# First attention of a hybrid encoder trunk: the orientation of the probability-times-value product, and where its outputs are divided and turned

**Profiler page.** One profiled execution on the slowest core, in us unless ns is written; L12 is line 12 of the kernel. 1 busy time (PEld: TensorE's weight loads), 2 busy tenths in 40 slices (PEclk: granted clock), 3 DMA queues, 4 the chain that ended last, 5 costly groups with the idle time before them and its releaser, 6 DMA issues. The chain is left out here.

```text
span 2563.6 us, 34417 instructions
## 1 busy us (share of the span) xinstructions
PE 2321.3 (91%) x11448; PEld 1751.2 (68%) x11448; DVE 1871.2 (73%) x2487; ACT 1548.6 (60%) x2036; POOL 287.0 (11%) x260
## 2 busy tenths in 40 slices
PE   7899989779999999939999999998967999999992
PEld 6666658557777777627788888876855777777771
DVE  5775582679898898958566676556367988989885
ACT  5554461448778777735555665546145777877772
POOL 0000020012122111030000000003001221211102
PEclk9999999879999999969999999999988999999996
DMA  3113021479999999952000000001147999999995
GB/s 124 26 34 121 25 66 44 172 253 401 396 395 404 396 394 403 382 177 92 25 25 25 25 25 8 17 25 66 44 173 276 396 399 394 400 394 396 402 368 217
DMA packets 132045, 538.52 MB, mean 210 GB/s; under 512 B 25776, under 2 KB 54576, under 8 KB 82832
## 3 DMA queue, kind: packets, MB, share of 16 engines
q1 hardware_dynamic: 113040, 470.67, 48.1%
q0 software_dynamic: 18944, 67.12, 7.5%
HBM read 487.54 MB, written 50.20 MB: 210 GB/s over the span
## 5 line engine op out<-in xcount | busy, mean ns | idle before, releaser
L1645 DVE TENSOR_TENSOR m_lo_gate<-m_raw_gate,m_hi_gate 128x2048 fp32r<-128x2048 f32 x132 | 298.7, 2290 | 80.7 <-ACT m_hi_gate L1640 79.8
L1645 DVE TENSOR_TENSOR m_lo_up<-shared,m_hi_up 128x2048 fp32r<-128x2048 f32 x128 | 292.2, 2284 | 5.5 <-ACT m_hi_up L1640 5.1
L1645 DVE TENSOR_TENSOR m_lo_down<-m_raw_down,m_hi_down 128x2048 fp32r<-128x2048 f32 x124 | 279.9, 2282 | 9.6 <-ACT m_hi_down L1640 9.6
L1640 ACT CAST m_hi_down<-m_raw_down 128x2048 fp32r<-128x2048 f32 x124 | 236.2, 1907 | 51.0 <-DMA m_raw_down<-in_moe_w_down_dram 48.9
L1640 ACT CAST m_hi_gate<-m_raw_gate 128x2048 fp32r<-128x2048 f32 x132 | 247.3, 1907 | 23.4 <-DMA m_raw_gate<-in_moe_w_gate_dram 23.3
L1640 ACT CAST m_hi_up<-shared 128x2048 fp32r<-128x2048 f32 x128 | 244.5, 1912 | 20.9 <-DMA shared<-in_moe_w_up_dram 19.9
L1761 PE MATMUL m_G<-m_hi_gate,m_x_hi 128*96 128x512 f32 x512 | 205.9, 402 | 11.3 <-DVE m_x_lo L1871 11.3
L1761 PE MATMUL m_U<-m_hi_up,m_x_hi 128*96 128x512 f32 x512 | 205.2, 401 | 0.0
L1762 PE MATMUL m_G<-m_hi_gate,m_x_lo 128*96 128x512 f32 x512 | 204.5, 399 | 0.0
L1763 PE MATMUL m_G<-m_lo_gate,m_x_hi 128*96 128x512 f32 x512 | 203.3, 397 | 0.0
L1762 PE MATMUL m_U<-m_hi_up,m_x_lo 128*96 128x512 f32 x512 | 201.9, 394 | 0.0
(11 more groups left out here) (384 smaller groups left out, 4899.1 us busy)
## 6 DMA issues: line engine op xcount, KB each, us to landing
m_raw_gate<-in_moe_w_gate_dram SPq DMA_DIRECT2D x128, 1024.0 KB, 11.3
shared<-in_moe_w_up_dram SPq DMA_DIRECT2D x128, 1024.0 KB, 12.7
m_raw_down<-in_moe_w_down_dram SPq DMA_DIRECT2D x124, 1024.0 KB, 11.9
out_rows<-m_y POOLq DMA_DIRECT2D x64, 384.0 KB, 7.9
a1n_rows<-in_diff_w_qkv_dram SPq DMA_DIRECT2D x21, 512.0 KB, 5.6
out_rows<-a0n_gain SPq DMA_DIRECT2D x1, 8064.0 KB, 37.4
x_res<-in_x_dram SPq DMA_DIRECT2D x4, 1024.0 KB, 9.7
a0n_rows<-in_swa_w_o_dram SPq DMA_DIRECT2D x8, 512.0 KB, 3.3
```

Of the source, the lines that this page charges most:

```text
L1640: act.copy(self.hi[w][:, cut], self.raw[w][:, cut]).then_inc(self.hi_done[w], 1)
L1645: eng.tensor_tensor(self.lo[w][:, cut], self.raw[w][:, cut], self.hi[w][:, cut].bitcast(F32), ALU.subtract)\
```

**Old kernel.**

| what | value |
|---|---|
| median of 3 runs | 2561.88 us (2559.78 to 2565.21) |
| the profiled execution's own time | 2565.62 us |
| its span in the profile | 2563.6 us |
| TensorE (PE) busy | 2321.3 us, 91% |
| VectorE (DVE) busy | 1871.2 us, 73% |
| ScalarE (ACT) busy | 1548.6 us, 60% |
| TensorE busy in 200 to 270 us, inside the first attention | 63.98 of 70 us |
| VectorE busy in the same stretch | 42.73 us |
| ScalarE busy in the same stretch | 33.40 us |
| granted TensorE clock in the same stretch | 0.98 of full speed |

**Reference program.**

```python
def windowed_gqa_attention(h, w_qkv, w_o, sink):      # 1024 tokens, 16 query heads, 4 key/value heads of 64
    ...
    def block(args):                                  # 128 queries against up to 384 keys
        ...
        logits = jnp.einsum('bqkgd,bskd->bkgqs', qi, kb).astype(jnp.float32)
        logits = logits - slopes * dist.astype(jnp.float32)
        logits = jnp.where(valid, logits, -jnp.inf)
        m = jnp.maximum(jnp.max(logits, axis=-1, keepdims=True), sink_l)
        p = jnp.exp(logits - m)
        denom = jnp.sum(p, axis=-1, keepdims=True) + jnp.exp(sink_l - m)
        probs = (p / denom).astype(vb.dtype)
        return jnp.einsum('bkgqs,bskd->bqkgd', probs, vb)
    out = lax.map(block, (qb, jnp.arange(nb)))
    out = out.transpose(1, 0, 2, 3, 4, 5).reshape(b, s, SWA_HEADS * HEAD_DIM)
    return out @ w_o
```

**Patch.** The four heads' turned probabilities stand still and v moves, 64 columns at a time, so a tile takes four matmuls with a query per row of the output. v is held once instead of twice. The probabilities stay undivided; the output is multiplied by the inverse sum when VectorE takes it out of PSUM. The output, now with a query per partition, is turned by TensorE ahead of the output projection, and the high and low parts are made from the turned banks. The turn of the first output tile stands ahead of the last block's product.

```diff
@@ storage @@
-        v_rows = sb("a0_v_rows", [P, NT, 2, HEAD], F32)
+        v_rows = sb("a0_v_rows", [P, NT, HEAD], F32)
-        oT = t.x[:, :, :].rearrange("p a (k n) -> p a k n", k=KD)
+        o_rows = t.x[:, :, :].rearrange("p a (g n) -> p a g n", g=KV)
+        turned_o = lambda tt: S[:, 2:4, :] if tt == 0 else TB
@@ ScalarE @@
+                def o_high(tt):
+                    for b in range(2):
+                        act.wait_ge(o_turned, 2 * tt + b + 1)
+                        if tt >= 2:
+                            act.wait_ge(out_proj.done, tt - 1)
+                        act.copy(out_proj.o_hi[:, tt % 2, b * HALF:(b + 1) * HALF], turned_o(tt)[:, b, :])\
+                           .then_inc(out_proj.o_hi_done, 1)
...
                             out_proj.high_weights(act, i)
+                            if i == NT - 1:
+                                o_high(0)
...
-                for tt in range(NT):
-                    act.wait_ge(oT_ready, (KV - 1) * NT + tt + 1)
-                    if tt >= 2:
-                        act.wait_ge(out_proj.done, tt - 1)
-                    for b in range(2):
-                        act.copy(out_proj.o_hi[...], oT[:, tt, 4 * b:4 * b + 4, :]).then_inc(out_proj.o_hi_done, 1)
+                for tt in range(1, NT):
+                    o_high(tt)
@@ VectorE @@
-                        for copy in range(2):
-                            last = dve.tensor_copy(v_rows[:, 4 * b:4 * b + 4, copy, :], source)
-                        last.then_inc(v_rows_ready, 1)
+                        dve.tensor_copy(v_rows[:, 4 * b:4 * b + 4, :], source).then_inc(v_rows_ready, 1)
...
-                    def normalise(i):
+                    def total(i):
                         n = 8 * g + i
                         dve.wait_ge(exp_done, n + 1)
                         own(dve.tensor_tensor(sum4[:, i % 2, :], sum4[:, i % 2, :], exs4[:, i % 2, :], ALU.add))
                         own(dve.reciprocal(inv4[:, i % 2, :], sum4[:, i % 2, :]))
-                        for h in range(QH):
-                            row = probs[:, i % 3, h, 0:tiles[i] * P]
-                            last = dve.tensor_scalar(row, row, inv4[:, i % 2, h:h + 1], None, ALU.mult)
-                        last.then_inc(probs_ready, 1)
 
                     def heads_out(i):
                         dve.wait_ge(pv_done, 8 * g + i + 1)
-                        out = O[:, i % 2, :].rearrange("p (h n) -> p h n", h=QH)
-                        for e, part in enumerate((slice(0, 64), slice(64, 128))):
-                            last = dve.tensor_copy(oT[part, i, bass.ds(2 * g, 2), :], out[part, e:QH:2, :])
-                        last.then_inc(oT_ready, 1)
+                        dve.tensor_tensor(o_rows[:, i, bass.ds(g, 1), :].rearrange("p a (h n) -> p (a h) n", h=QH),
+                                          O[:, i % 2, 0:QH * HEAD].rearrange("p (h n) -> p h n", h=QH),
+                                          inv4[:, i % 2, :].unsqueeze(2).broadcast_to((P, QH, HEAD)), ALU.mult).then_inc(o_ready, 1)
...
                     if last_group:
                         o_part(0)
-                        o_part(1)
                     heads_out(NT - 1)
...
-                    while own.n < OWN:
-                        own(dve.tensor_copy(exs4[:, 0, 0:1], sink4[:, 0:1]))
...
-                    if 1 < tt + 1 < NT:
+                    if tt + 1 < NT:
                         o_part(tt + 1)
@@ TensorE @@
+                def turn_o(tt):
+                    pe.wait_ge(o_ready, (KV - 1) * NT + tt + 1)
+                    if tt == 0:
+                        pe.wait_ge(biased, 4 * NT * KV)
+                    for b in range(2):
+                        if tt >= 2:
+                            pe.wait_ge(out_proj.o_lo_done, 2 * (tt - 1) + b + 1)
+                        for a in range(4):
+                            last = pe.transpose(turned_o(tt)[:, b, a * P:(a + 1) * P],
+                                                t.x[:, tt, (4 * b + a) * P:(4 * b + a + 1) * P], t.ident[:, :])
+                        last.then_inc(o_turned, 1)
...
-                        pe.wait_ge(probs_ready, n + 1)
+                        pe.wait_ge(exp_done, n + 1)
...
-                            return pe.matmul(O[:, i % 2, :],
-                                             v_rows[:, blocks[i][0] + j, :, :].rearrange("p a b -> p (a b)"),
-                                             pT[:, i % 2, j, :], start=(j == 0), stop=(j == tiles[i] - 1))
+                            for h in range(QH):
+                                last = pe.matmul(O[:, i % 2, h * HEAD:(h + 1) * HEAD], pT[:, i % 2, j, h * P:(h + 1) * P],
+                                                 v_rows[:, blocks[i][0] + j, :], start=(j == 0 and h == 0),
+                                                 stop=(j == tiles[i] - 1 and h == QH - 1))
+                            return last
...
+                        if last_group and i == NT - 1:
+                            turn_o(0)
                         product(i)
 
-                group(0, True)
-                with pe.Fori(1, KV) as g:
-                    group(g, False)
+                group(0, True, False)
+                with pe.Fori(1, KV - 1) as g:
+                    group(g, False, False)
+                group(KV - 1, False, True)
                 for tt in range(NT):
+                    if tt + 1 < NT:
+                        turn_o(tt + 1)
                     out_proj.tensor(pe, tt)
```

More of the change, by code:

```diff
@@ L537, in windowed_attention @@
         scores, scores_seen, biased = t.sem("a0_scores"), t.sem("a0_scores_seen"), t.sem("a0_biased")
-        stats, exp_done, probs_ready = t.sem("a0_stats"), t.sem("a0_exp_done"), t.sem("a0_probs_ready")
+        stats, exp_done, o_turned = t.sem("a0_stats"), t.sem("a0_exp_done"), t.sem("a0_o_turned")
         p_turned, pT_ready = t.sem("a0_p_turned"), t.sem("a0_pT_ready")
-        pv_done, oT_ready = t.sem("a0_pv_done"), t.sem("a0_oT_ready")
+        pv_done, o_ready = t.sem("a0_pv_done"), t.sem("a0_o_ready")
+        turned_o = lambda tt: S[:, 2:4, :] if tt == 0 else TB
         spare_zeroed = t.sem("spare_zeroed")
@@ L620, in _ @@
                 group(KV - 1, True)
-                for tt in range(NT):
-                    act.wait_ge(oT_ready, (KV - 1) * NT + tt + 1)
-                    if tt >= 2:
-                        act.wait_ge(out_proj.done, tt - 1)
-                    for b in range(2):
-                        act.copy(out_proj.o_hi[:, tt % 2, b * HALF:(b + 1) * HALF].rearrange("p (k n) -> p k n", k=4),
-                                 oT[:, tt, 4 * b:4 * b + 4, :]).then_inc(out_proj.o_hi_done, 1)
+                for tt in range(1, NT):
+                    o_high(tt)
             @block.vector
@@ L643, in _ @@
                 dve.wait_ge(sink_loaded, 16)
-                OWN = 4 + 5 * NT
+                OWN = 2 + 4 * NT
                 def o_part(tt):
@@ L649, in o_part @@
                         part = slice(b * HALF, (b + 1) * HALF)
[L650 to L653, removed]
+                        dve.tensor_tensor(out_proj.o_lo[:, tt % 2, part], turned_o(tt)[:, b, :],
+                                          out_proj.o_hi[:, tt % 2, part].bitcast(F32), ALU.subtract).then_inc(out_proj.o_lo_done, 1)
                 def group(g, last_group):
@@ L717, in group @@
                             value_rows(0)
-                            normalise(0)
+                            total(0)
                     for i in range(NT):
@@ L724, in group @@
                         else:
-                            normalise(i)
+                            total(i)
                         if i >= 1:
@@ L750, in _, with group @@
             def _(pe):
-                def group(g, first_group):
+                def turn_o(tt):
[9 more added lines that the diff above has]
+                        last.then_inc(o_turned, 1)
+                def group(g, first_group, last_group):
                     def value_rows(b):
@@ L797, in product @@
                         if i >= 2:
-                            pe.wait_ge(oT_ready, n - 1)
+                            pe.wait_ge(o_ready, n - 1)
                         times_v(0)
```

**Estimate beforehand.** TensorE was taken to set the pace in the first attention, busy 63.98 of 70 us. Product +5, transposes +8 and give-back -5 summed to +8 us, so about 2570 us, range 2549 to 2582 us.

**Outcome.** The kernel now needs 0.56% more time.

The changed kernel took 2577.83 us, the median of 4 runs (2573.26 to 2578.6), against 2560.83 us of the kernel before in the same comparison. The ratio is 1.0056 with a 95% interval of 1.0045 to 1.0068, so by the ratio the change costs 14 us (12 to 17). The two medians alone lie 17 us apart; the ratio is that of the means, 2576.9 us for the four runs and 2562.6 us for 19 runs of the kernel before. The profiled execution took 2577.8 us with a span of 2575.4 us. The prediction said 2570, slower.

A forecast was written before the change was run, and what follows sets the result against it.

The forecast's parts named there:

- The product: First attention, probabilities times v on TensorE: eight 64-column records, bound by their loads, cost about 1.0 us; +5 us over 88 tiles.
- The transposes: 64 added output turns, nearly all on TensorE between output projection matmuls: 0.97 us per eight loads, +7.8 us in all.
- The give-back from VectorE's relief: Starts and ends of groups: without the division, ScalarE's copies come a little earlier for TensorE, which waits 18.4 us; -5 us.
- The clock, taken as unchanged: TensorE's granted clock: the forecast's sum had no term for any change in it.
- The other side, 2544 us: Loads hide, so a 64-column record takes 0.09 us instead of 0.12, saving 21 us; chance of over 0.2% faster 0.2.

**Why the prediction was right in its direction and short in its size.**

The changed kernel took 14 us more (12 to 17), 2577.8 us. The main cause is that turned probabilities standing still make the product a stream of matmul records with 64 moving columns, and with those TensorE spent more time at the granted clock of 1.2 GHz, the lower of its two levels (37.5 us instead of 17.1). With 128 moving columns in each of the same records, and nothing else changed on TensorE, the time at 1.2 GHz was 17.1 us again and the kernel took 2568.4 us, 9.5 us less (about 6 to 13). The second cause is the 64 transposes of the output: added alone to the kernel before they cost 5.1 us (2.8 to 7.7). The two make 14.6 us. Why short records go with the slow clock is not shown.

The forecast was 2570 us (2549 to 2582), as a sum of three terms and with the clock left as it was.

- **The product, forecast at +5 us (0 to +12), by the argument that a record of few columns is bound by the load of 128 columns beside it.** The mechanism was right. Sixteen loads span 1.91 us with 64 moving columns and 1.91 us with 128. The size was smaller still: from block to block 5.89 us instead of 5.87, so less than 1 us over the 32 blocks. The two orders cost the same because moving 128 fp32 columns takes about as long as loading 128: the old records of 512 moving columns took 0.96 / 2 = 0.48 us each, 0.12 us per 128. By the Trainium skill, page "TensorE: Matmul & The Clock Gate", section "LDWEIGHTS (loading the stationary operand)", the time of a load goes with its columns, at 1.2 per nanosecond, which for 128 makes an estimate of 107 ns. The trace comes near it at full clock, as sixteen loads, the last of about 0.19 us, start (1.91 - 0.19) / 15 = 0.115 us apart; at a granted 1.2 GHz the sixteen span 3.54 us.
- **The transposes, forecast at +7.8 us from the length of eight loads.** They were added on TensorE's path as said, but a turn costs 0.79 us from its first record to the next matmul, 6.3 us for eight; the 0.97 us of a group of eight loads holds the whole length of its last one, which the following work overlaps.
- **The give-back from VectorE's relief, forecast at -5 us.** None could be measured. With the division put back on the probabilities the ratio to the kernel before was 1.0051 (1.0034 to 1.0068) against 1.0056 (1.0045 to 1.0068), and TensorE's wait for ScalarE's copies fell only from 18.4 to 16.8 us with the change and was 18.7 with the division back. By the program this wait lies behind a chain of transpose, copy and product on TensorE and ScalarE that the division is no part of.
- **The clock, taken as unchanged.** This is the step that failed: the sum had no term for it. Between 40 and 490 us the kernel before spent 17.1 us at 1.2 GHz and the changed one 37.5. Three profiles with 64-column records (the change, the change without its transposes, the change with the division back) have 37.5, 51.2 and 34.1 us; three with wider ones (the kernel before, the same with the transposes added, the change with 128 moving columns) have 17.1, 13.7 and 17.1. In the worst piece, 370.3 to 384.0 us, sixteen product records took 3.51 us instead of 1.94. By the runs it is worth 9.5 us (about 6 to 13). In the traces the difference is smaller: against the kernel before the end of the output projection moves by 13.1 us, of which eight turns are 6.3, a later start ahead of the first product 0.7 and the blocks under 1, which leaves 5 to 6 us; and with 128 moving columns the same stretch was 5.9 us shorter. Where the rest of the 9.5 us lies is not shown.
- **The other side, 2544 us, if a short record ran in 0.09 us.** At full clock it kept to about 0.115 us, so this never came into play.

The terms that were off, +5 and -5 for the product and the relief, cancelled each other by luck, so the sum of what was foreseen (+8) lies near the transposes' 5 to 6 us, and the missing 9.5 us for the clock is what separates the forecast from the measurement. That 2577.8 us lies inside the range rests on the range's width; the larger part of the loss was not foreseen.

What stays open: which property of the stream the clock follows. Before the slow piece, from 360 to 370 us, PE was busy for 7.98 us in the changed kernel and 7.95 us in the kernel before, so the busy column does not tell the two apart. The loads were busier there, 7.56 us against 4.58, but with 128 moving columns they were busy for 8.23 us and the clock did not fall. Nor does an idle stretch of TensorE tell them apart. Its wait for the copy ahead of a block's product was as long in the kernel before (first row) as just ahead of the slow piece in the changed one (second row), and longer with 128 moving columns (third row), where TensorE stayed at 2.4 GHz:

```profile
365.48 1.12 PE L791 MATMUL a_TO<-a_pT,a_v_rows 128*128 128x512 f32 x2 [1.32 <-ACT a_pT L614]
368.21 1.07 PE L798 MATMUL a_TO<-a_v_rows,a_pT 128*128 128x64 f32 x8 [1.33 <-ACT a_pT L625]
371.61 1.13 PE L800 MATMUL a_TO<-a_v_rows,a_pT 128*128 128x128 f32 x8 [1.63 <-ACT a_pT L625]
```

By the Trainium skill, page "TensorE: Matmul & The Clock Gate", section "Part 1: The HAM clock gate", the gate follows how busy the array has been. If the profile's busy time is taken for that, the trace does not agree: from 370 to 390 us PE is busy for 20.00 of 20 us at a granted 0.66. It also was not tried whether wider records in the last two blocks alone would bring the time back; in the traces the last group holds 3.8 of the 5.9 us.

**What to carry to other kernels.**

When an operand is exchanged so that the moving side gets narrow, count the records and their loads first: here fp32 records with a load of 128 columns each kept to about 0.115 us, so 64 moving columns cost as much as 128. Then look at the granted clock of the stretches, not only at busy time, before and after; a narrower stream can be slower with the same work. Taking work from an engine that was waiting already (VectorE, 42.73 of 70 us busy) gave nothing back that could be measured here, and the transposes that paid for it landed on the engine that sets the pace.

**What was not expected of the hardware.**

Doubling the moving columns of 704 product records, to compute values that nobody reads, made the kernel 9.5 us faster (2577.8 to 2568.4 us), as TensorE was granted 2.4 GHz for about 20 us more (37.5 against 17.1 us at 1.2 GHz). And the granted clock was 0.66 over 20 us in which the profile has TensorE busy all the time.
